# A two-layer hybrid trunk: start-up loads, queues and the order of statistics and down projection rearranged

## The edit

The convolution weights are loaded first on SyncE's queue, in float32, and cast by VectorE; GpSimd's queue starts with `w_ag`. `stg0` moves to the region of `vg`, and `sg` and `wsst` move to that of the Toeplitz tiles. The expansion is divided three to one between VectorE and ScalarE, two parts are expanded before the first row blocks and two after blocks 9 and 11, and ScalarE's queue writes them to DRAM. The last tile's y move is divided between the queues of SyncE and GpSimd, and the convolution groups take later places. The statistics of convolution tiles 1 to 3 and their application come earlier. In the down projection the wait for the activations is per row tile in every chunk, and in the last chunk the down projection of row block `slot - 4` follows the gate and up of each slot. The leads of the transposes are 5 (from 6) and 10 (from 12).

```diff
-CONV_AT = [(0, "z", 0), (0, "z", 1), (0, "u", 0), (0, "u", 1), (0, "u", 2), (1, "v", 1), (1, "v", 3), (1, "z", 0),
-           (1, "z", 1), (1, "u", 0), (1, "u", 1), (1, "u", 2)]
+CONV_AT = [(0, "u", 0), (0, "u", 1), (0, "u", 2), (1, "v", 1), (1, "v", 3), (1, "z", 0), (1, "z", 1), (1, "u", 0),
+           (1, "u", 1), (1, "u", 2), (2, "v", 1), (2, "v", 3)]
...
-    sg = [alloc("sg%d" % i, [128, DA], F32, rD(9216 + 1536 * i)) for i in range(2)]
-    wsst = alloc("wsst", [128, 4, 128], BF16, rD())
+    sg = [alloc("sg%d" % i, [128, DA], F32, rT(1536 * i)) for i in range(2)]
+    junk = alloc("junk", [128, D], BF16, rD(1024))
+    wsst = alloc("wsst", [128, 4, 128], BF16, rT(3072))
...
+    def lead_of(s, l):
+        return 4 if s == 0 and l == 0 else 10 if l > 0 else 5
...
+    def y_pieces(e, j, parts, sem):
+        for b in parts:
+            for c4 in range(4):
+                i0 = 1 + 16 * j + b
+                e.dma_start(out=pbuf[32 * c4:32 * c4 + 32, i0:i0 + 13:4, :],
+                            in_=yst[j % 2][32 * b:32 * b + 32, :, c4 * NG:(c4 + 1) * NG]).then_inc(sem, 16)
...
         def down(s, l, ci, tc):
...
-            if ci < LASTC:
-                if tc == 0:
-                    e.wait_ge(d_wd.sem, d_wd.at(s, l, ci))
-                    e.wait_ge(dv_.sem, dv_.at("bank", "up", s, l, f0 + nf - 1, NJ - 1))
-            elif tc % 4 == 0:
+            if tc == 0:
                 e.wait_ge(d_wd.sem, d_wd.at(s, l, ci))
+            if tc % 4 == 0:
                 e.wait_ge(dv_.sem, dv_.at("bank", "up", s, l, f0 + nf - 1, tc // 4))
...
                         for f in range(f0, f0 + nf):
                             gate_up(s, l, f, j)
...
-                        for q in range(4):
-                            down(s, l, ci, 4 * j + q)
+                            slot = 4 * j + f - f0
+                            if slot >= 4:
+                                down(s, l, ci, slot - 4)
+                            if nx is not None and slot >= 16 - lead_of(*nx):
+                                norm_tr((1,) + nx, slot - 16 + lead_of(*nx))
+                    for q in range(4):
+                        down(s, l, ci, 12 + q)
...
     def vector_engine(e):
...
+        e.wait_ge(d_wl.sem, d_wl.at())
+        e.tensor_copy(out=wl4[:], in_=wlF[:]).then_inc(dv_.up("wl4"), 1)
...
-            for c4 in range(2):
+            for c4 in range(3):
...
         expand(0)
+        expand(1)
...
-                if first and tc in (1, 3):
-                    expand(2 + tc // 2)
+                if first and tc in (9, 11):
+                    expand(2 if tc == 9 else 3)
...
+                if j == NJ - 1:
+                    ln_a(s, l, 1)
                 pool_finals(s, l, j)
             gate_b(s, l, NJ - 1)
-            ln_a(s, l, 1)
...
-                if tc % 4 == 0 and 4 <= tc < 12:
-                    ln_a(s, l, tc // 4 + 1)
+                if tc in (2, 6):
+                    ln_a(s, l, tc // 4 + 2)
...
     def scalar_engine(e):
...
                 expand(0)
+                expand(1)
                 for tc in range(4):
                     sq_first(s, tc)
                 hb_act(t1, 1)
+                toe_write(0)
                 hb_act(t1, 3)
-                expand(1)
+                toe_write(1)
...
             ya_put(s, l, 0)
+            cn_apply(s, l, 1)
...
-                if tc % 4 == 1 and tc + 4 < NTC:
+                if tc in (4, 8):
                     cn_apply(s, l, tc // 4 + 1)
...
     def gpsimd_engine(e):
...
+        def y_half(s, l):
+            e.wait_ge(dv_.sem, dv_.at("bank", "a", s, l, NTC - 1))
+            d_ph.up(s, l)
+            y_pieces(e, NJ - 1, (2, 3), d_ph.sem)
...
     def sync_engine(e):
...
+        e.wait_ge(dv_.sem, dv_.at("wl0"))
+        d_wl.up()
+        for c4 in range(4):
+            e.dma_start(out=wlF[32 * c4:32 * c4 + CW, :, :],
+                        in_=conv_w_d[:, :, c4 * NG:(c4 + 1) * NG].rearrange("l k g -> k l g")).then_inc(d_wl.sem, 16)
...
-        for tc in range(8, 12):
+        for tc in range(8, NTC):
             x_load(0, tc)
-        toe_write(0)
-        for tc in range(12, NTC):
-            x_load(0, tc)
-        for r in range(1, 4):
-            toe_write(r)
...
+            e.wait_ge(dv_.sem, dv_.at("bank", "a", s, l, NTC - 1))
             for n in range(NTOE):
                 toe_load(s, l, n)
             y_move(s, l, 3)
```

More of the change, by code:

```diff
@@ L217, in build_pass @@
     wl4 = alloc("wl4", [128, L, NG], BF16, c)
-    stg = [alloc("stg0", [128, 24, 2, 128], BF16, rU()), alloc("stg1", [128, 24, 2, 128], BF16, rR(12512))]
+    stg = [alloc("stg0", [128, 24, 2, 128], BF16, rD()), alloc("stg1", [128, 24, 2, 128], BF16, rR(12512))]
     c = rC()
@@ L222, in build_pass @@
     pvst = [alloc("pvst%d" % i, [32, 128], F32, c) for i in range(L)]
+    wlF = alloc("wlF", [128, L, NG], F32, c)
     bank = [nc.alloc_psum_tensor("bank%d" % i, [128, 512], F32) for i in range(8)]
@@ L247, in build_pass @@
     d_wo = Count(nc, "dma_wo", values, 16 * 3)
-    d_p = [Count(nc, "dma_p%d" % i, values, 16 * 16) for i in range(NJ)]
+    d_p = [Count(nc, "dma_p%d" % i, values, 16 * (16 if i < NJ - 1 else 8)) for i in range(NJ)]
+    d_ph = Count(nc, "dma_p_half", values, 16 * 8)
     d_ct = [Count(nc, "dma_ct%d" % i, values, 16 * 16) for i in range(NJ)]
@@ L380, in conv @@
                     e.wait_ge(d_p[j].sem, d_p[j].at(s, l))
+                e.wait_ge(d_ph.sem, d_ph.at(s, l))
                 e.wait_ge(gp_.sem, gp_.at("pad", s, l))
@@ L497, in tensor_engine @@
             first = s == 0 and l == 0
-            lead = 4 if first else 12 if l > 0 else 6
+            lead = lead_of(s, l)
             if first:
@@ L676, in final @@
                                    op0=ALU.mult, op1=ALU.mult).then_inc(dv_.up("fin", s, tc), 1)
-        for i in range(2):
-            e.memset(stg[i][:].rearrange("p g s t -> p (g s t)").bitcast(F32), 0.0).then_inc(dv_.up("stg0", i), 1)
+        e.memset(wlF[:], 0.0).then_inc(dv_.up("wl0"), 1)
+        e.memset(stg[0][:].rearrange("p g s t -> p (g s t)").bitcast(F32), 0.0).then_inc(dv_.up("stg0"), 1)
         e.memset(mcol[0:64, :], 0.0).then_inc(dv_.up("mcol0"), 1)
@@ L699, in expand @@
                 e.wait_ge(ac_.sem, ac_.at("bank", "ck", 0, 11))
+            elif r == 1:
+                e.wait_ge(gp_.sem, gp_.at("stg1"))
             elif r >= 2:
                 e.wait_ge(d_tw[r % 2].sem, d_tw[r % 2].at(r - 2))
-            for c4 in range(2):
+            for c4 in range(3):
                 ps = slice(32 * c4, 32 * c4 + 32)
@@ L727, in vector_engine @@
                     norm_put(t1, tc)
-                expand(1)
             for tc in range(NTC):
                 glu(s, l, tc)
-                if l == 0 and s > 0 and tc < 3:
-                    final(s - 1, 13 + tc)
+                if l == 0 and s > 0 and tc < 4:
+                    final(s - 1, 12 + tc)
                 if tc + lead < NTC:
                     norm_put(t1, tc + lead)
-                if first and tc in (1, 3):
-                    expand(2 + tc // 2)
+                if first and tc in (9, 11):
+                    expand(2 if tc == 9 else 3)
             for j in range(NJ):
@@ L789, in vector_engine @@
                         slot = 4 * j + fi
[L790 to L801, removed]
+                        if slot >= 4:
+                            for h in range(2):
+                                add_x(slot - 4, h, "dn", s, l, ci, slot - 4, h)
+                        if l + 1 == L and slot >= 5:
+                            final(s, slot - 5)
+                        if nx is not None and slot >= 16 - lead_of(*nx):
+                            norm_put((1,) + nx, slot - 16 + lead_of(*nx))
+                if ci == LASTC:
+                    for tc in range(12, NTC):
+                        for h in range(2):
+                            add_x(tc, h, "dn", s, l, ci, tc, h)
+                        if l + 1 == L and (tc == 12 or nx is None):
+                            final(s, tc - 1)
                 if ci < LASTC:
@@ L805, in vector_engine @@
                             add_x(tc, h, "dn", s, l, ci, tc, h)
-            if l + 1 == L:
-                final(s, 15 if nx is None else 12)
+            if nx is None:
+                final(s, 15)
     def scalar_engine(e):
@@ L812, in square @@
             if tag[0] == 3:
-                junk = hT[:, tc // 4, 2 * (tc % 4):2 * (tc % 4) + 2, :].rearrange("p k t -> p (k t)")
+                rest = hT[:, tc // 4, 2 * (tc % 4):2 * (tc % 4) + 2, :].rearrange("p k t -> p (k t)")
+            elif edge(tag) and tc >= 7:
+                rest = junk[:]
+                if tc > 7:
+                    e.wait_ge(ac_.sem, ac_.at("sq", tag, tc - 1))
             else:
-                junk = hb_of(tag, tc)[:]
+                rest = hb_of(tag, tc)[:]
                 if hb_prev(tag, tc) is not None:
                     e.wait_ge(pe_.sem, pe_.at("T", tag, hb_prev(tag, tc)))
```

(96 more changed lines are left out.)

1 line of the change is left out of this document (removed).

## The computation

```python
for l in range(2):                                   # x: (16, 2048, 1024) float32
    h = rms_norm(x, norm1_g[l])
    z = h @ w_in[l]                                  # 1792 columns: za 768, zb 768, zc 256
    a, gate = split(za); y = a * sigmoid(gate)       # A: GLU
    y = causal_depthwise_conv(y, conv_w[l], width=31) + conv_b[l]
    ya = silu(layer_norm(y)) @ w_pw[l]
    u, v = split(gelu(zb)); v = layer_norm(v)        # B: causal 128x128 mixing inside chunks
    yb = u * (tril(w_s[l, head]) @ v + b_s[l])
    yc = (trailing means over 2/4/8/16 of zc - zc) @ w_pool[l] * pool_scale[l]   # C
    x = x + concat(ya, yb, yc) @ w_out[l]
    h = rms_norm(x, norm2_g[l])
    gate, up = split(h @ w_gate_up[l])               # 2 x 2816 columns
    x = x + (silu(gate) * up) @ w_down[l]
return rms_norm(x, final_g)
```

## The kernel as it stood

| | before |
|---|---|
| time, median of 3 | 2891.39 us (2885.36 to 2949.47) |
| profiled execution | 2890.05 us |
| its span on the slowest core | 2888.5 us |
| spans of the 8 cores | 2873.0 to 2888.5 us |
| mean granted TensorE clock | 0.977 to 0.981 |
| TensorE busy | 2721.4 us, 94% |
| VectorE / ScalarE / GpSimd busy | 1186.3 / 792.8 / 549.2 us |

### Its profile

The page is one execution under the profiler, slowest core; times in us unless marked ns, Lnnn a source line. Parts: engine busy times, 40 slices in busy tenths (PEclk is TensorE's granted clock), DMA queues, the critical chain, the costliest instruction groups (busy, mean ns, idle before and its releaser), DMA issues.

```text
span 2888.5 us, 41568 instructions; the slowest of 8 cores (2873.0 to 2888.5 us)
## 1 busy us (share of the span) xinstructions
PE 2721.4 (94%) x14838; PEld 1355.9 (47%) x14838; DVE 1186.3 (41%) x1924; ACT 792.8 (27%) x1308; POOL 549.2 (19%) x660
## 2 busy tenths in 40 slices
PE   3699999999999999999988999999999999999998
PEld 2364444444456444444445544444445644444443
DVE  4356432314536623232463652322343464323146
ACT  4435552011433420101253441011033253010112
POOL 3404400000311610000151260000032043000001
PEclk9899999999999999999999999999999999999999
DMA  8647434230044462221373634232103361222302
GB/s 207 115 107 132 66 81 74 34 47 15 3 92 98 77 80 37 33 42 22 83 202 87 108 47 62 41 40 37 15 15 56 100 104 23 30 41 32 45 15 117
DMA packets 244095, 192.28 MB, mean 67 GB/s; under 512 B 87676, under 2 KB 201400, under 8 KB 243640
## 3 DMA queue, kind: packets, MB, share of 16 engines
q0 software_dynamic: 137152, 94.18, 24.0%
q1 hardware_dynamic: 106744, 95.43, 12.0%
HBM read 233.89 MB, written 30.93 MB: 92 GB/s over the span
## 4 chain that ended last, share of the span: by engine, by line
PE 85%; SPq 4%; issue 3%; DMA 2%; POOL 2%; DVE 2%; ACT 2%; DVEq 0%; POOLq 0%; ACTq 0%
PE bank L299 72%; PE bank L445 6%; SPq L1241 4%; PE bank L370 2%; PE bank L389 1%; PE bank L390 1%; PE bank L309 1%; POOL hb L1057 1%; ACT cn L910 1%; DMA pbuf<-yst 1%; DVE act L778 1%; DMA x_sb<-x 1%; DMA wl<-conv_w 0%; ACT stg L930 0%; PE bank L429 0%
## 5 line engine op out<-in xcount | busy, mean ns | idle before, releaser
L299 PE MATMUL bank<-hT,ring 128*128 128x512 bf16 x5632 | 1225.0, 379 | 0.0
L299 PEld LDWEIGHTS bank<-hT,ring 128*128 128x128 bf16 x5632 | 549.7, 98 | 656.5
L299 PE MATMUL bank<-wd,act 128*128 128x512 bf16 x2816 | 612.3, 379 | 27.0 <-DVE act L778 25.9
L778 DVE TENSOR_TENSOR act<-t,bank 128x512 bf16<-128x512 f32 x352 | 242.0, 688 | 926.5 <-PE bank L299 861.4
L666 DVE TENSOR_TENSOR x_sb<-x_sb,bank 128x512 f32<-128x512 f32 x640 | 437.4, 687 | 363.3 <-PE bank L299 273.6
L1012 ACT ACTIVATE t<-bank 128x512 f32<-128x512 f32 x352 | 209.7, 596 | 1363.9 <-PE bank L299 1362.0
L299 PEld LDWEIGHTS bank<-wd,act 128*128 128x128 bf16 x2816 | 273.5, 98 | 363.2 <-issue 37.4
L445 PE MATMUL bank<-w_out_sb,hT 128*128 128x512 bf16 x1024 | 242.2, 393 | 0.0
L1096 POOL DMA_DIRECT2D ring<-w_gate_up x88 | 77.7, 893 | 814.0 <-PE bank L299 808.4
L1057 POOL TENSOR_SCALAR hb<-x_sb,rsd 128x1024 bf16<-128x1024 f32 x70 | 201.0, 2872 | 12.6 <-POOL rsd L1041 10.7
L299 PE MATMUL bank<-w_ag,hT 128*128 128x384 bf16 x1024 | 181.5, 337 | 3.6 <-DVE yst L569 3.6
(11 more groups left out here) (125 smaller groups left out, 1628.9 us busy)
## 6 DMA issues: line engine op xcount, KB each, us to landing
ring<-w_gate_up POOLq DMA_DIRECT2D x88, 512.0 KB, 7.9
toe<-toe_scratch SPq DMA_DIRECT2D x96, 256.0 KB, 2.9
wd<-w_down POOLq DMA_DIRECT2D x12, 1536.0 KB, 12.8
x_sb<-x SPq DMA_DIRECT2D x32, 512.0 KB, 7.4
out<-ost SPq DMA_DIRECT2D x32, 512.0 KB, 3.3
w_ag<-w_in POOLq DMA_DIRECT2D x8, 768.0 KB, 20.7
toe_scratch<-stg SPq DMA_DIRECT2D x4, 1536.0 KB, 9.7
pbuf<-yst SPq DMA_DIRECT2D x256, 24.0 KB, 2.3
```

The lines of the kernel that those rows point to most:

```text
L299: ins = e.matmul(out, a, b, start=(n == 0), stop=(n == len(pairs) - 1))
L778: e.tensor_tensor(out=act[:, f - f0, j * NT:(j + 1) * NT], in0=tt_[n % 2][:], in1=bank[BK("up", s, l, f, j)][:], op=ALU.mult).then_inc(BK. ...
```

## A guess before measuring

TensorE, busy 2721 of 2888 us, bounds the kernel, so only 167 us of waits can return. Terms of 85 us plus about 5 for the clock take 2891 to 2801; 5 us back gives 2805 us, range 2775 to 2840.

## Timing with the edit

Faster: a run takes 3.0% less time than it did.

The changed kernel takes 0.9699 of the time before, with a 95% interval of 0.9682 to 0.9715: 3.0%, or 87 of 2888 us. Its profiled execution took 2796.55 us, with a span of 2794.9 us on the slowest core.

A forecast was written before the change was run, and what follows sets the result against it.

The forecast's parts named there:

- Statistics: Transposes of the normalised convolution output wait for ScalarE in 11 places, 25.2 us; asked for earlier, most go: 20 us.
- the clock of the whole kernel: Across the kernel, fewer gaps in TensorE's work should leave more time at the full clock: about 5 us.
- Down projection: Seven waits a layer for the last activation tile, 25.9 us in all; only each layer's last stays: gain 22 us.
- The feared loss: Interleaved last chunk: VectorE's additions hold each of 48 slots 2.8 us; 132 us return, about 2935 us; slower: chance 0.02.
- Last y move: Before the convolution, 15.3 us of waits for pbuf; two queues and convolution two groups later cover it: gain 13 us.
- The start: Kernel start and first GLU stage: three terms of 9, 13 and 8 us, 30 us in all.
- an earlier load of the convolution weights: At the start, conv_w first on SyncE's queue lands at 11 us instead of 20.4 us: gain 9 us.
- the waits for normalised rows: Waits for hb, 20.1 us, behind ScalarE's expansions of 5.6 us each; these halve and two move: 13 us.
- those behind the gated product: 12.8 us of waits, mostly y moves that stood behind Toeplitz writes on one queue: gain 8 us.
- The 5 us that the prediction took off: Convolution ends later and the next sequence's statistics start later: perhaps 5 us lost, 2801 becoming 2805 us.

The follow-up runs named there:

- the whole start: Kernel before with only conv_w first on SyncE's queue, expansion three to one, Toeplitz writes on ScalarE's queue, moved buffers and later Toeplitz loads: ratio 0.9969, 9 us.

## Afterwards

### Why the prediction was right, and where it was wrong

The forecast was 2805 us, a gain of 86 us. The kernel gained 3.0% (0.9682 to 0.9715), 87 us. The direction and the size came out as forecast, but two terms were off by 16 and 21 us in opposite directions and cancelled, so the nearness of the total is luck.

**The main cause.** The gain is made of waits of TensorE that engines outside it had caused, and of the low clock behind some of them. The largest part is the statistics of the convolution tiles: made earlier and alone, they gave 36 us (ratio 0.9876). The down projection per row block with its shorter leads alone gave 24 us (0.9917), the last y move on two queues with the later convolution 12 us (0.9958), the whole start 9 us (0.9969). TensorE's idle time fell by 68 us, and its busy time by 25 us for the same matmuls.

**Statistics: mechanism right, size off.** The prediction took 20 us from the 25.2 us of waiting for ScalarE's normalised tiles, and 5 us for the clock of the whole kernel. This part alone gave 36 us. The term that was mis-sized is the clock: behind each of the two waits of 2.7 us in the first output projection of the slowest core, the granted clock of the next 3.5 us was 0.67 and 0.63, and 16 matmuls that take 3.62 us took 5.30 us behind the first. Without the waits each output projection ran at 1.00 instead of 0.95 and took about 63.5 instead of 73.6 us.

**Down projection: right.** The prediction took 22 us from the waits for the last activation tile. The part alone gave 24 us, and one wait of 3.3 us stayed. The waits here were about 1 us and the clock was 1.00 before, so the gain is the waits themselves. The feared loss, VectorE falling behind in the interleaved last chunk, did not come: no wait in the list grew by more than about 1 us.

**Last y move: right in later layers.** The prediction took 13 us from the waits for the re-tiled copy `pbuf`. With the last move on two queues and the convolution later, and nothing else, the kernel gained 12 us, and the wait vanished altogether. In the whole change 13.2 us of it are back in the first layer, which belongs to the next step.

**The start: wrong.** Three terms were forecast, 9 us from an earlier load of the convolution weights, 13 us from the waits for normalised rows and 8 us from those behind the gated product, 30 us in all; the start alone gave 9 us. Two of its steps failed. The first was that conv_w, first on its queue, would let TensorE begin at 11 us: it began at 21.7 us, 1.3 us later than before, as the load still shared the DMA engines with w_ag and x. With those held back it began at 9.5 us, and even then the last group of its first work started only 2.6 us earlier, because of three pauses between the groups. The second was that a shorter GLU stage is kept: it ended 26.1 us earlier, but the late Toeplitz writes and the loads of w_out then fell on the last y move, whose pieces landed after a median of 13.4 us or more, and the next stage took 15.7 us longer. Putting the move ahead of the Toeplitz loads only turned the 13.2 us wait into one of 10.4 us for the Toeplitz tiles (ratio 0.9695 against 0.9699).

The other two terms of the start were nearly right in their waits: those for normalised rows in the GLU stage fell from 20.1 to 9.1 us, and those behind the gated product from 12.8 to 4.8 us. A further wait for the first normalised rows, 15.0 us before and 16.8 us after, had no term. Faster matmuls in the GLU stage gave 9 us that had no term either.

**Open.** Which transfer to take out of the first convolution's way was not tried. The pauses at the start each end 2.2 to 2.6 us after a packet of the instruction queue starts, but no run moved those packets. The 5 us that the prediction took off for a later convolution and later statistics of the next sequence were not measured by themselves.

### What to carry to other kernels

Price a wait of TensorE by its length and by what the granted clock does behind it: waits of 2.7 us mostly cost 4.0 to 4.4 us here, waits of about 1 us only themselves. When a stage is made to end earlier, look at which transfers it will now meet, because moving a load to another queue changes who issues it and not which DMA engines carry it. Take a large change apart into parts that run alone: the sum came out right here although one term was 16 us too small and another 21 us too large.

### What the runs showed of the hardware

In the kernel before, the granted clock stayed at 1.00 behind the 27 waits of about 1 us for the activations, and behind 32 waits of 1.2 to 1.4 us no matmul was slower. Behind 57 of 64 waits of 2.7 us (all eight cores) the next row block took 1.3 to 1.7 us longer, behind 7 it did not. The clock also fell without a wait: to 0.50 from 204.6 to 208.6 us, in the stage with the convolution, where TensorE was busy all the time.

In one stretch of 35 us of heavy traffic (120 to 155 us) small moves inside SBUF took a median of 13.4 to 21.0 us to land, against 2.0 us from 800 to 860 us in the kernel before.

At the start, with the conv_w load done early, TensorE still paused three times, 6.6, 4.8 and 4.2 us, after 215, 125 and 125 pairs of weight load and matmul, while the DMA engines were busy with x and w_ag; the same three pauses were 3.6, 1.3 and 1.2 us in the changed kernel. Each ended 2.2 to 2.6 us after a 16 KB packet of the instruction queue had started. The Trainium skill ("Runtime: NRT & Kernel Launch", Instruction fetch mechanics) says that instructions are fetched in blocks of 256 through a DMA queue; 125 pairs are 250 instructions, and the packets in the pauses fit that, but no run isolated it.
